# Cross attention's tail in another order with two output banks, and lower halves of the projection rounded over a longer stretch

### What does this kernel compute?

```python
def cross_attend(h, mem_k, mem_v, wq, q_norm, wo):
    q = rms_norm((h @ wq).reshape(B, L, X_HEADS, X_HD), q_norm)          # 4 heads of 128
    s = einsum('blhd,bmhd->bhlm', q, mem_k) * (X_HD ** -0.5)             # 256 memory tokens
    p = softmax(s, axis=-1)
    o = einsum('bhlm,bmhd->blhd', p, mem_v).reshape(B, L, X_W)
    return o @ wo                                                        # 512 x 2048
...
x = x + cross_attend(rms_norm(x, norm_x), mem_k, mem_v, wq_x, q_norm_x, wo_x)
u = rms_norm(x, norm_ffn) @ w_up                                         # 2048 x 8192
x = x + square(relu(u)) @ w_down
```

### What was edited?

The output of heads 0 and 2 goes to one bank and that of heads 1 and 3 to another (before: heads 0 to 2 to one, head 3 to another). In `cross`, `dt` goes ahead of the output of head 1, the last of the eight `mv` chunks goes behind `dv` and `do`, and `dz` goes ahead of the output of head 2. The waits follow from that. `wo_lo` takes a list of tiles: while the projection runs VectorE rounds 0, 2, 2, 1, 1, 1, 1, 1 tiles beside chunks 0 to 7, and 3, 2 and 2 tiles beside the MLP's chunks 0, 1 and 2, behind the weight split and the state steps of that chunk. Before it was 0 beside chunk 0, 2 beside each of chunks 1 to 7, and 2 behind chunk 7. ScalarE's code differs only by the order of `cross`.

```diff
         def xo_bank(h):
-            return M[3 if h < 3 else 2][:, 0:SEQ]
+            return M[3 - h % 2][:, 0:SEQ]
...
-                 ("mv", 5), ("xo", 1), ("xs", 3), ("mv", 6), ("dt",), ("xp", 2), ("xm", 3), ("mv", 7), ("dv", 0), ("dv", 1),
-                 ("do",), ("xp", 3), ("xo", 2), ("dz",), ("xo", 3)]
+                 ("mv", 5), ("dt",), ("xo", 1), ("xs", 3), ("mv", 6), ("xp", 2), ("xm", 3), ("dv", 0), ("dv", 1), ("do",),
+                 ("mv", 7), ("xp", 3), ("dz",), ("xo", 2), ("xo", 3)]
+        lo_in_wo = ((), (0, 1), (2, 3), (4,), (5,), (6,), (7,), (8,))
+        lo_in_up = ((9, 10, 11), (12, 13), (14, 15))
...
             def xp(h):
...
+                if h >= 2:
+                    pe.wait_ge(sem["xo_hi"], 2)
+                    pe.wait_ge(sem["xo_lo"], 2)
...
             def xo(h):
                 pe.wait_ge(sem["xp_out"], h + 1)
-                if h in (1, 2):
-                    pe.wait_ge(sem["xo_hi"], h)
-                    pe.wait_ge(sem["xo_lo"], h)
-                elif h == 0:
+                if h == 0:
...
             def dt():
                 pe.wait_ge(sem["dve_once"], before["xd_prob"] + 1)
-                pe.wait_ge(sem["xo_lo"], 2)
+                pe.wait_ge(sem["xo_hi"], 1)
+                pe.wait_ge(sem["xo_lo"], 1)
...
-            def wo_lo(n):
-                for j in range(2):
-                    m = 2 * n + j
+            def wo_lo(tiles):
+                for m in tiles:
                     dve.wait_ge(sem["ffn_hi"], m + 1)
                     stt(act_lo[0][:, m, :], xT[:, m, :], gcol[:, 48 + m:49 + m], f32(act_hi[0][:, m, :]), MUL,
                         SUB).then_inc(sem["ffn_lo"], 1)
...
             for n in range(8):
                 split(CH_WO + n + RING - 1)
-                if n:
-                    wo_lo(n - 1)
+                wo_lo(lo_in_wo[n])
                 for j in range(2):
...
                     add_x(2 * n + j, TL_WO + 2 * n + j)
-            wo_lo(7)
...
             def up(q, i, skip=0, first=False):
                 for n in range(8):
                     split(CH_FFN + 8 * skip + n + RING - 1, q * 64 + i * 8)
...
+                    if first and n < 3:
+                        wo_lo(lo_in_up[n])
                     if first and n == 2:
```

### What did one profiled run look like?

How to read it: one execution, slowest core, us unless ns; L and a number is a source line. 1 busy time by engine, 2 the same in 40 slices (tenths; PEclk the granted TensorE clock), 3 DMA queues, 4 the chain that set the end, 5 groups by cost and what they waited for, 6 DMA issues and landing times.

```text
span 1339.4 us, 27591 instructions
## 1 busy us (share of the span) xinstructions
PE 1321.3 (99%) x10144; PEld 1298.1 (97%) x10144; DVE 859.0 (64%) x1316; ACT 634.4 (47%) x922; POOL 112.4 (8%) x155
## 2 busy tenths in 40 slices
PE   7999999999999999999999999999999999999999
PEld 7998999999999989999999999999999999999999
DVE  7767888765756469776445776445777445677443
ACT  7675666677544466443333434333434333444331
POOL 0022001100523113001000001000001000000000
PEclk9999999999999999999999999999999999999999
DMA  9687445755755976547745456754456744545553
GB/s 380 258 216 261 138 134 184 219 160 205 287 172 170 297 276 250 186 157 287 246 158 172 155 174 246 272 161 168 157 171 225 293 162 167 164 157 196 173 164 126
DMA packets 77693, 272.72 MB, mean 204 GB/s; under 512 B 8605, under 2 KB 17645, under 8 KB 75953
## 3 DMA queue, kind: packets, MB, share of 16 engines
q1 hardware_dynamic: 59184, 215.49, 47.4%
q0 software_dynamic: 18304, 56.31, 12.6%
q10 hardware_dynamic: 144, 0.09, 0.0%
HBM read 259.11 MB, written 13.77 MB: 204 GB/s over the span
## 4 chain that ended last, share of the span: by engine, by line
PE 85%; DVE 7%; ACT 3%; DMA 3%; issue 2%; SPq 0%; DVEq 0%; ACTq 0%
PE g L543 81%; PE m L543 3%; DMA raw<-in_stream 2%; ACT arena L1005 2%; DVE wlo L1496 2%; DVE arena L1482 1%; DVE arena L1479 1%; ACT whi L1023 1%; DVE b_lo L1482 0%; DMA arena<-in_memT 0%; DVE arena L1485 0%; ACT b_hi L1005 0%; DVE arena L1471 0%; DVE arena L1475 0%; DVE small L1756 0%
## 5 line engine op out<-in xcount | busy, mean ns | idle before, releaser
L1496 DVE TENSOR_TENSOR wlo<-raw,whi 128x1024 fp32r<-128x1024 f32 x388 | 477.0, 1233 | 311.8 <-ACT whi L1023 291.7
L1023 ACT ACTIVATE whi<-raw 128x1024 fp32r<-128x1024 f32 x388 | 409.3, 1060 | 461.0 <-PE g L543 390.6
L543 PE MATMUL g<-a_hi,whi 128*128 128x288 f32 x1632 | 354.7, 299 | 1.0 <-ACT a_hi L1005 1.0
L543 PE MATMUL g<-a_lo,whi 128*128 128x288 f32 x1632 | 349.7, 295 | 0.0
L543 PE MATMUL g<-a_hi,wlo 128*128 128x288 f32 x1632 | 348.8, 295 | 0.0
L543 PE MATMUL g<-b_hi,whi 128*128 128x288 f32 x1344 | 289.2, 297 | 0.2
L543 PE MATMUL g<-b_lo,whi 128*128 128x288 f32 x1344 | 288.0, 295 | 0.0
L543 PE MATMUL g<-b_hi,wlo 128*128 128x288 f32 x1344 | 286.5, 294 | 0.0
L543 PEld LDWEIGHTS g<-a_hi,whi 128*128 128x128 f32 x1632 | 261.4, 188 | 5.2 <-issue 2.0
L543 PEld LDWEIGHTS g<-a_lo,whi 128*128 128x128 f32 x1632 | 261.9, 188 | 0.0
L543 PEld LDWEIGHTS g<-a_hi,wlo 128*128 128x128 f32 x1632 | 261.9, 188 | 0.0
(11 more groups left out here) (187 smaller groups left out, 775.6 us busy)
## 6 DMA issues: line engine op xcount, KB each, us to landing
raw<-in_stream SPq DMA_DIRECT2D x388, 512.0 KB, 3.5
arena<-v_scratch POOLq DMA_DIRECT2D x8, 2048.0 KB, 13.6
arena<-in_state_C POOLq DMA_DIRECT2D x16, 512.0 KB, 11.7
arena<-in_kdT POOLq DMA_DIRECT2D x8, 512.0 KB, 9.4
arena<-in_cache_mem_v POOLq DMA_DIRECT2D x8, 512.0 KB, 9.2
out_s_C<-arena POOLq DMA_DIRECT2D x8, 512.0 KB, 5.8
arena<-in_xT SPq DMA_DIRECT2D x4, 576.0 KB, 8.4
arena<-in_memT SPq DMA_DIRECT2D x4, 512.0 KB, 7.2
```

Of the source, the lines that this page charges most:

```text
L543: return pe.matmul(out, lhsT, rhs, start=start, stop=stop, skip_group_check=True)
L1023: act.activation(whi[:, s], raw[:, s], ACT.Copy).then_inc(sem["hi_done"], 1)
L1496: dve.tensor_tensor(wlo[:, s], raw[:, s], f32(whi[:, s]), SUB).then_inc(sem["chunk_split"], 1)
```

### What were the times without the change?

| | us |
|---|---|
| median of 3 runs (lowest, highest) | 1340.98 (1340.1, 1341.02) |
| the profiled execution's own time | 1341.2 |
| its span in the profile | 1339.4 |
| TensorE busy | 1321.3 (99%) |
| VectorE busy | 859.0 (64%) |
| ScalarE busy | 634.4 (47%) |
| TensorE busy from 470 to 492.3 us (cross attention's end) | 21.73 of 22.30 |
| TensorE busy from 492.3 to 519.4 us (the projection's 8 chunks) | 25.96 of 27.10 |
| VectorE busy in the same 27.10 us | 23.56 |
| TensorE starts projection chunk 0, chunk 7 | 492.37, 515.01 |
| last load of the sample's memory values issued; longest landing of the 8 | 465.0; 14.9 |

### What was expected?

TensorE was taken to bound the kernel, only its idle time counting. MLP waits of 4.3 us less 1.3 us gained in the projection made 3.0 us slower, taken as 2.8: 1343.8 us, range 1341.0 to 1346.2.

### Did it help?

New time over old: 1.0022, so close to no change.

The change makes the kernel slower: 1344.02 us (median of 12 runs, 1342.53 to 1344.73) against 1340.54 us for the kernel before beside it (12 runs, 1339.46 to 1341.63). The ratio is 1.0022, with a 95% interval of 1.0015 to 1.003. In a later comparison the same kernel came out at 1.0021 (1.0012 to 1.003).

The account below looks back on a forecast made before the run.

Parts of the forecast that it names:

- The kernel is bound by TensorE, so only its idle time counts: Whole kernel: TensorE sets the time; in cross attention's end it was busy 21.73 of 22.30 us.
- The lower halves that move into the MLP come back as two waits: MLP start: TensorE waits 2 us for tile 11, then another 2.3 us behind VectorE's 5.5 us of work.
- Both waits in the projection go: Projection: with one tile less to round per chunk VectorE keeps up; waits of 0.99 and about 0.3 us go, 1.3 gained.
- The new order and the second bank are worth nothing: Cross attention's end: the half microsecond of TensorE's idle time lies ahead of what moves, so no gain.
- The sum, 3.0 us, put at 2.8: Whole kernel: 4.3 - 1.3 = 3.0 us slower, taken as 2.8 since an earlier weight chunk would start VectorE's row earlier.
- The strongest way to the other side: MLP start: late chunks land early enough for all lower halves; only the 1.3 us gain stays, 1339.7 us; no separate chance.

### Why was the prediction right, and where its sum was off?

The main cause of the measured 0.22% (1344.02 against 1340.54 us) is the place of the lower halves of tiles 9 to 15: behind the weight split and the state steps of MLP chunks 0 to 2 in VectorE's program, where TensorE needs them sooner. With the very same instructions put ahead of those splits the kernel took 1340.42 us, 0.9996 of the kernel before. In the traces that place makes 2.8 us of the 3.8 by which MLP chunk 3 starts later.

- **The kernel is bound by TensorE, so only its idle time counts.** Right. TensorE's busy time was 1320.4 us after and 1321.3 before; the difference is in waits, most of it at the start of the MLP.

- **The lower halves that move into the MLP come back as two waits, 2 us ahead of chunk 2 and 2.3 us ahead of chunk 3, together 4.3 us.** Right in mechanism; that the sum came out so exactly is partly luck, since its two terms were off in opposite directions. The chain came as forecast: last adds, ScalarE's upper halves, its square, its split, VectorE's split, two state steps, three lower halves; it ended 1.4 us later than forecast (527.77, not 526.4), and TensorE came only 0.65 us later (chunk 0 at 518.65 us, not 518.0), so the first wait was 2.69 us and not 2. For the second, VectorE's 5.5 us came as forecast (527.77 to 533.29), but the forecast set them against a bare chunk of 3.2 us; TensorE has four other matmuls between chunks 2 and 3 (1.13 us, at 531.13), so it waited 1.14 us and not 2.3. From MLP chunk 0 to chunk 3 it took 14.83 us, against 10.53 before: 4.3 us, of which the two waits make 3.83; the rest is for the most part an overlap that the second wait breaks, since before chunk 3 started at 529.80 us, 0.38 us ahead of the end of those four matmuls. With the lower halves in their old places and the rest of the change kept, it was 10.53 us again.

- **Both waits in the projection go, a gain of 1.3 us.** This is the term that was mis-sized. The wait ahead of MLP chunk 0, 0.99 us, did go; the one ahead of projection chunk 7 grew from 0.3 to 1.11 us. From TensorE's first row of head 0's output in cross attention (ahead of it nothing was changed) to MLP chunk 0 the change gained only 46.81 - 46.33 = 0.48 us. With the lower halves rounded later but cross attention in its old order, both waits were gone and the gain was 46.81 - 45.26 = 1.55 us.

- **The new order and the second bank are worth nothing.** That is the step behind the mis-sized term. Up to the projection they gained 0.35 us (19.77 to 19.42). But the last chunk of the memory's values now comes later, GpSimd's state load waits for the write of those values and started 1.5 us later, and in the same stretch a weight chunk landed 1.3 us later; VectorE added tiles 10 and 11 later, and projection chunk 7 waited 1.11 us for their bank. Put back to its old place with the rest of the change kept, that chunk freed the wait and 0.83 us in the trace; by the stopwatch the two kernels (1343.89 and 1344.11 us) can't be told apart, so this part rests on the traces alone. The prediction read the move on TensorE and did not follow the transfers that hang on it.

- **The sum, 3.0 us, put at 2.8.** 4.3 - 0.5 = 3.8 us in the trace, 3.5 us between the medians. The likeliest time named, 1343.8 us, is 0.2 us off only because the kernel before came out at 1340.54 us beside the change and not at the 1340.98 it was reckoned from; as a difference the forecast, 2.8 us, was 0.7 us short, and the projection's gain, 0.8 us less than taken, accounts for that.

- **The strongest way to the other side, that late chunks land early enough for VectorE to have all lower halves in time.** It did not come; the weight chunk landed later, not earlier, so the 0.2 us taken off the sum for an earlier one had no ground either. Even with only the lower halves moved, where the chunk landed as before, TensorE waited 2.57 us ahead of MLP chunk 2.

What stays open: the second bank and the other moves in cross attention were not run by themselves, and the stopwatch and the traces do not fit to a microsecond. With only the lower halves moved, the trace puts MLP chunk 3 2.8 us later than before, but the median is 1.1 us up (ratio 1.0007, 0.9998 to 1.0016); with the whole change and the lower halves ahead of the splits, the trace puts it 1.0 us later, but the median is 0.7 us down (0.9987 to 1.0005). What the two disagree on does not lie behind MLP chunk 3, since from there to the end all profiles take the same time to within 0.1 us. The part ahead of the change moved by up to 1.7 us from profile to profile: in the three profiles where it took longest (472.23 to 472.94 us) TensorE's granted clock was 0.91 over one stretch of 20 us in it, and in the other four (471.27 to 472.21 us) it was 1.00 in every such stretch. That this is the reason was not shown.

### What carries over to other kernels?

Work that is taken off a busy engine and put later has to be placed by when its reader needs it, not only by where there is room: in an engine's fixed order it also waits for whatever its new neighbours ahead of it wait for. Here VectorE stood idle for 2.65 us in front of the very work that TensorE was waiting for, and with that work put ahead of the wait the kernel took 1340.42 us and not 1344.02. And when a step moves on the bounding engine, follow also the transfers that wait for its result, since here a large load started 1.5 us later, and a chunk of the weight stream landed 1.3 us later.

### What did the runs show of the hardware?

The clock fell after one wait and not after others. With only the lower halves moved and cross attention as before, TensorE's granted clock in the stretch behind its 2.57 us wait ahead of MLP chunk 2 was 0.56, so for the most part the lower level, 1.2 GHz, and 1.00 (2.4 GHz) again from 530.2 us on (busy time by stretch; columns: stretch, its length, busy time of PE, PEld, DVE, ACT and POOL, granted clock, DMA share, GB/s):

```profile
523.70:526.30 2.60, 0.06 (x1) 0.00 (x0) 2.42 (x6) 2.47 (x3) 0.26 (x1) 1.00 0.56 197
526.30:530.20 3.90, 3.87 (x18) 3.90 (x19) 3.76 (x6) 0.00 (x0) 0.00 (x0) 0.56 0.67 242
530.20:533.00 2.80, 2.80 (x19) 2.59 (x19) 1.64 (x4) 0.69 (x2) 0.00 (x0) 1.00 0.87 309
```

In the change itself the same wait, 2.69 us, was followed by a clock of 1.00. The slower chunk cost nothing: it ran into time in which chunk 3 would have waited for tile 15 (ready at 530.69 + 1.06 = 531.75 us, chunk 3 at 531.87), and from MLP chunk 0 to chunk 3 both kernels took the same, 14.85 and 14.83 us.

VectorE's rounding of two lower halves took 2.11 us and not 1.06 where GpSimd's add of squares began ahead of the second one. The kernel before, VectorE (timeline):

```profile
516.18 2.11 DVE L1482 SCALAR_TENSOR_TENSOR a_lo<-arena,gcol,a_hi 128x288 fp32r<-128x288 f32 x2
```

GpSimd in the same stretch (timeline):

```profile
516.37 1.60 POOL L2362 TENSOR_TENSOR arena<-arena 128x576 f32<-128x576 f32 x1 [1.20 <-ACT arena L1005]
```

The second of the two alone took 1.57 us, from 516.72 to 518.29, right ahead of the adds of tiles 12 and 13 at 518.33 for which TensorE waited. Where the second rounding began first, it was not slowed: two took 1.06 us from 509.09 us on, and GpSimd's add, begun at 509.70, took 1.75 us and not 1.42. No run here took GpSimd's adds away, so that they are the reason was not shown. The Trainium skill, page "SBUF — State Buffer", section "Who interferes with whom", says that a VectorE instruction with two SBUF inputs contends with a GpSimd instruction that reads SBUF; the trace agrees as far as it goes, since the rounding reads two such inputs, and the add of a PSUM tile took 0.94 us beside a GpSimd add too.

While the state load ran, a weight chunk took far longer to land: those issued from 488 to 500 us took 11.7 us in the median before (two chunks) and 11.9 after (three), against 3.5 us over the whole run before. The Trainium skill, page "DMA: Bandwidth & Descriptors", section "Rules for kernel authors", says that transfers of two queues spread over the same 16 DMA engines; the trace after agrees as far as it goes, with their busy share at 0.94 from 495 to 519 us.
